# Down matrices of the experts issued from ScalarE's DMA queue instead of SyncE's

## What was changed

The down matrices' waits and issues leave SyncE's body and stand at the end of ScalarE's body, after the work on the extra blocks. The conditions, the sizes, the slots and the semaphores are the same; SyncE still issues the up matrices. The first loads of the four slots, made before this stage, are not touched.

```diff
@@ experts, sync
                         stand_alone(sp)
                         load_up(sp, t, expert_at(it + 1, 2 * i + c), 2 * i + c)
-                    sp.wait_ge(yy_mm, n + 1)
-                    stand_alone(sp)
-                    for c in range(2):
-                        load_down(sp, t, expert_at(it + 1, 2 * i + c), 2 * i + c)
             loops(sp, body)
@@ experts, scalar
                     evict(n + 1, (i + 1) % PW)
                 for c in range(2):
                     extra(act, first[c], first[c + 1], step)
+                if within(fixed, PW):
+                    act.wait_ge(yy_mm, n + 1)
+                    stand_alone(act)
+                    for c in range(2):
+                        load_down(act, t, expert_at(it + 1, 2 * i + c), 2 * i + c)
 
             evict(0, 0)
             turned_extra(1)
```

## What the kernel has to compute

```python
D_MODEL, N_EXPERTS, TOP_K, D_EXPERT = 1024, 64, 8, 256

def routed_experts(h, idx, wts, w1, w3, w2):
    ...
    def expert_group(args):
        tok, wt, e = args
        xb = h_pad[tok]
        hid = jax.nn.silu(xb @ w1[e]) * (xb @ w3[e])
        return (hid @ w2[e]) * wt[:, None]
    ...

def channel_sublayer(x, shift, scale, gate, w_router, e_bias, w1, w3, w2, ws1, ws3, ws2, ln_g, ln_b):
    ...
    idx, wts = route(h, w_router, e_bias)
    y = (jax.nn.silu(h @ ws1) * (h @ ws3)) @ ws2 + routed_experts(h, idx, wts, w1, w3, w2)
    return post_norm(x, gate * y.reshape(B, S, D), ln_g, ln_b)
```

## Baseline

| | |
|---|---|
| median of 3 runs | 1379.59 us (1376.73 to 1379.78) |
| the profiled execution | 1377.32 us, its span 1375.5 us |
| mean granted TensorE clock | 0.916 |
| TensorE matmul busy | 1045.7 us (76%) |
| VectorE busy | 444.5 us (32%) |
| ScalarE busy | 237.9 us (17%) |
| GpSimd busy | 213.5 us (16%) |
| DMA moved | 349.67 MB, mean 254 GB/s over the span |
| expert matrices, SyncE's queue | 192 issues of 1024.0 KB |

### Its profile

How to read it: one execution, slowest core, us unless ns; L and a number is a source line. 1 busy time by engine, 2 the same in 40 slices (tenths; PEclk the granted TensorE clock), 3 DMA queues, 4 the chain that set the end, 5 groups by cost and what they waited for, 6 DMA issues and landing times.

```text
span 1375.5 us, 23639 instructions
## 1 busy us (share of the span) xinstructions
PE 1045.7 (76%) x8381; PEld 667.6 (49%) x8382; DVE 444.5 (32%) x838; ACT 237.9 (17%) x473; POOL 213.5 (16%) x368
## 2 busy tenths in 40 slices
PE   3289999997677499948677777777786787856865
PEld 2287777875566244443344444344443344423432
DVE  4323232334954111777611111111111112111118
ACT  1122122233555200010110111011110111000111
POOL 0001121100000000000222222222231232322211
PEclk9999999998689799958799899889998999988988
DMA  8565867552026395059196799987999978899955
GB/s 292 138 227 196 297 207 259 186 174 83 1 93 231 120 299 154 16 187 360 38 353 247 274 341 396 377 307 278 382 374 396 359 294 294 315 390 395 409 216 213
DMA packets 98651, 349.67 MB, mean 254 GB/s; under 512 B 15141, under 2 KB 20453, under 8 KB 73886
## 3 DMA queue, kind: packets, MB, share of 16 engines
q1 hardware_dynamic: 83006, 315.56, 62.9%
q0 software_dynamic: 13856, 30.13, 6.8%
q10 hardware_dynamic: 1728, 3.15, 0.6%
HBM read 331.25 MB, written 29.59 MB: 262 GB/s over the span
## 4 chain that ended last, share of the span: by engine, by line
PE 24%; DMA 17%; issue 6%; DVE 2%; SPq 1%; POOL 1%; ACT 0%; POOLq 0%; DVEq 0%; ACTq 0%
DMA W<-w 9%; PE PS L1647 8%; DMA hT<-h_rows,ixo 7%; PE PS L1662 6%; PE PS L1678 4%; PE PS L1703 3%; PE PS L1653 1%; PE PS L1717 1%; PE PS L1635 1%; PE PS L1693 0%; DMA W<-expert_rows 0%; SPq L1211 0%; PE PS L1670 0%; DVE hido L1773 0%; SPq L1541 0%
## 5 line engine op out<-in xcount | busy, mean ns | idle before, releaser
L1647 PE MATMUL PS<-W,XT 128*32 128x256 f32 x2048 | 132.5, 416 | 56.3 <-DMA W<-w 32.0
L1647 PEld LDWEIGHTS PS<-W,XT 128*32 128x32 f32 x2048 | 81.3, 120 | 122.5 <-issue 99.5
L1662 PE MATMUL PS<-W,XTo 128*64 128x256 f32 x1216 | 140.2, 383 | 0.0
L1662 PEld LDWEIGHTS PS<-W,XTo 128*64 128x64 f32 x1216 | 93.5, 138 | 44.5 <-issue 11.2
L428 DVE TENSOR_TENSOR w_lo<-raw,w_hi 128x2048 fp32r<-128x2048 f32 x26 | 59.5, 2289 | 146.6 <-ACT w_hi L390 146.6
L1678 PE MATMUL PS<-W,hidTo 128*64 128x512 f32 x304 | 86.3, 691 | 16.4 <-DVE hidTo L1776 10.8
L361 PE MATMUL PS<-w_hi,u_hi 128*128 128x512 f32 x240 | 95.7, 399 | 0.2 <-DVE w_lo L428 0.2
L361 PE MATMUL PS<-w_hi,u_lo 128*128 128x512 f32 x240 | 94.8, 395 | 0.0
L361 PE MATMUL PS<-w_lo,u_hi 128*128 128x512 f32 x240 | 94.7, 395 | 0.0
L1703 PE MATMUL PS<-W,hidT 128*32 128x512 f32 x512 | 66.3, 637 | 26.5 <-issue 23.2
L1768 DVE TENSOR_TENSOR hid<-sg,PS 64x256 f32<-64x256 f32 x32 | 19.7, 614 | 180.1 <-ACT sg L1732 180.1
(11 more groups left out here) (334 smaller groups left out, 1534.6 us busy)
## 6 DMA issues: line engine op xcount, KB each, us to landing
W<-w SPq DMA_DIRECT2D x192, 1024.0 KB
raw<-w_in SPq DMA_DIRECT2D x26, 1024.0 KB, 9.6
oaT<-w_ada SPq DMA_DIRECT2D x8, 1536.0 KB, 7.7
W<-expert_rows SPq DMA_DIRECT2D x24, 512.0 KB, 13.0
obT<-w_ada SPq DMA_DIRECT2D x8, 512.0 KB, 8.1
kc<-cache_k_diff SPq DMA_DIRECT2D x8, 512.0 KB, 4.8
vc<-cache_v_diff SPq DMA_DIRECT2D x8, 512.0 KB, 3.7
Wa<-p_a SPq DMA_DIRECT2D x4, 1024.0 KB, 12.1
```

Of the source, the lines that this page charges most:

```text
L1647: mm = pe.matmul(PS[64 * h + 32 * c:64 * h + 32 * c + 32, UP_B + i, 0:F], XT[:, i, k, 32 * c:32 * c + 32], t.W13[:, 2 * i + c, h, k], star ...
L1662: mm = pe.matmul(PS[64 * h:64 * h + 64, XH_B, 0:F], XTo[:, k], t.W13[:, slot, h, k], start=k == 0, stop=k == KD - 1)
```

## Measured

Change in run time: +1.6%.

The changed kernel took 1401.02 us (median of 5 runs, 1388.52 to 1401.93), the kernel before 1378.92 us (median of 5, 1373.24 to 1379.78). The ratio is 1.0157, with a 95% interval of 1.0123 to 1.0191: slower by 22 us. The profiled execution of the changed kernel was its fastest, 1388.52 us; a second profile, shown with the experiments, is of one that took 1400.07 us.

What follows compares the result with a forecast made beforehand. The experts' path was taken to alternate between TensorE's waits for up matrices and, with many extra blocks, TensorE and the gathers. Late up matrices (+10 to +17 us) plus gathers (0 to +4 us) gave about +13 us: 1392 us, range 1378 to 1408 us.

Steps and rivals of the forecast that it cites:

- the mis-sized step: Experts' stage: +10 to +17 us for late up matrices and 0 to +4 us for gathers, summed to about +13 us.
- the delay is paid once for each stretch that ends in a drained queue, three or four times 3.3 to 5 us: Experts' stage: up matrices land later by sharing engines with down matrices; +10 to +17 us over three or four stretches.
- Within the last backlog nothing is added: Inside a saturated stretch of the experts' stage, the delay of up matrices does not add up; no further cost.
- ScalarE's new wait and issues are free: Experts' stage: no cost on the path, since ScalarE already waits for TensorE's next up product, 306.5 us in 28 waits.
- the gathers of token rows meet a second weight queue, 0 to +4 us: Extra blocks in the experts' stage: gathers, already 29.9 us of waits, meet a second weight queue; estimated 0 to +4 us.
- in the last backlog the last up matrices land where the down matrices ended, +3.3 us: End of the experts: last up matrices land at about 1307.3 us instead of 1304.0 us, +3.3 us.
- The rival, fuller engines and up matrices that no longer queue behind the down matrices of the pair before (1369 us): Experts' stage: a third of TensorE's 30.6 us waits for up matrices goes, giving 1369 us; chance of faster 0.14.

Runs made afterwards that it cites:

- the single queue with the late issue alone: Kernel before, all in SyncE's queue, with each pair's second expert's up matrices issued later but still ahead of the down matrices; 1389.19 us, ratio 1.0077.

## Looking back

### Why the prediction was right, and why its size was low

The predicted time was 1392 us, the measured median 1401.02 us, inside the range of 1378 to 1408 us. The sign and the mechanism were right; the sum was +13 us where 22 us were measured.

**The main cause.** The change lets a pair's down matrices overtake its up matrices, which TensorE needs first. In one queue the 4 MB of up matrices landed ahead of the 2 MB of down matrices. In two queues, with both backlogged, each got the same share: 2.03 MB and 2.02 MB in 10 us, where one queue had moved 3.76 MB. TensorE's idle time ahead of the up products rose from 56.3 to 73.1 us in one profile and to 70.7 us in a second. The runs show that it is the order that costs: with one of the two down matrices on ScalarE's queue the loss was 10.6 us instead of 24.5 us against the same runs of before, and with everything in SyncE's one queue, moving 2 MB of up matrices from ahead of the down matrices to behind them, at the same time of issue, cost 38.1 us (1389.19 to 1427.25 us). With ScalarE's new wait and two tiny transfers added, and all weights left on SyncE's queue, the kernel took 1377.90 us against 1375.78 us before, a ratio of 1.0002, so ScalarE's part is not the cause. The second of the two profiles is of an execution near the median, and 22.1 us longer than the one of before: 13.0 us of that are idle time of TensorE and 9.1 us slower products, whose tie to the order is not shown (see the mis-sized step).

**Forecast: the delay is paid once for each stretch that ends in a drained queue, three or four times 3.3 to 5 us.** Right as to the places, only in part as to the sizes. By the starts of the pairs' up products, the changed kernel falls behind the kernel before at three waits for weights: in one profile by 3.5 us at about 866 us, 4.0 us between 1018 and 1057 us and 6.7 us at 1232 us, 14.2 us in sum; in the other by 6.8, 2.7 and 7.3 us at the same pairs. Within the last backlog nothing is added, as forecast: in the first of these profiles the changed kernel was 5.1 us late when it began, 11.8 us late at its first wait for weights and 10.6 us late at its last up products. A fourth step, 3.9 us before 1001 us, is not of this kind: a wait for gathered rows lasted 3.55 us instead of 2.23 us, and the products behind it ran at half of the clock. At about 912 us the same thing befell the kernel before, and the changed one gained 4.6 us. Steps of this kind, in both directions, stand beside the payments for weights, and the two profiled spans differ by 11.2 us.

The Trainium skill, "DMA: Bandwidth & Descriptors", section "Queues, rings and completion order", states that each DMA engine goes round the queues that have work, one packet at a time. The equal shares of 48.9% and 48.7% agree with it. The same page of the Trainium skill, section "Issuing engines are not separate DMA queues", states that issuing from several engines saves only the sequencer's time for the issue; the two queues' 4.05 MB in 10 us beside 3.76 MB of one, both at a DMA share near 1.0, show no second set of engines either.

**Forecast: ScalarE's new wait and issues are free.** Right. With them alone added, the ratio of 1.0002 has an interval of 0.9977 to 1.0028, and VectorE waited 180.0 us for the SiLU against 180.1 us.

**Forecast: the gathers of token rows meet a second weight queue, 0 to +4 us.** The low end, in sum: TensorE waited 33.3 us for the rows of extra blocks before, 32.3 and 33.5 us in the two profiles after.

**Forecast: in the last backlog the last up matrices land where the down matrices ended, +3.3 us.** They did become the last to arrive: their products started at 1314.72 us, and the DMA share in 1310 to 1320 us was 0.33, while before, transfers ran on for some 3 us behind the up matrices. But this backlog cost 5.5 us from its beginning to its last up products, and not 3.3 us.

**The step that was mis-sized: the sum held waits alone, and priced them low.** It put slower products at nothing, without a reason. In the profiled execution of 1400.07 us TensorE was idle for 13.0 us more than in the kernel before, which is the +13 us forecast, and busy for 9.1 us more with the same products (1054.8 against 1045.7 us), together the 22.1 us between the spans. So the missing term is 9.1 us there; in the profiled execution of 1388.52 us it was 1.6 us beside 9.6 us of idle time. The waits had been added up low as well: three or four payments of 3.3 to 5 us make 10 to 20 us and not 10 to 17 us, and with 0 to 4 us for the gathers the middle is 17 us and not 13 us. That +13 us met the idle time is therefore partly luck.

The slower products are a matter of the clock: at about 1135 us of the slower profile the 16 down products of a pair took 3.64 us, in the faster one 1.92 us, and the granted clock there was 0.50 and 1.00, which is 1.2 and 2.4 GHz. Whether they follow from the change is open. No long wait stands ahead of that drop. A longer wait for weights did not bring slower products either: after 10.98 us of idle the 64 up products took 4.98 us, and in the kernel before, after 4.27 us, 6.46 us (3.66 us at the full clock). One later profile of the changed kernel, against one of the kernel before, is all that shows the 9.1 us. Where the order was changed more strongly, in one queue, the slower products came in two profiles of two (1066.5 and 1067.7 us busy against 1042.4 us) and made 25.3 of the 38.1 us, so there they do follow from the order, though by which step is open too.

**The rival, fuller engines and up matrices that no longer queue behind the down matrices of the pair before (1369 us).** It did not happen. The queue before already kept the engines at a share near 1.0 where it was backlogged, and the waits it should have cut grew from 32.0 to 56.2 us.

### What to carry to other kernels

Splitting this stream of loads over two queues gave up its order: while both were backlogged, each got half, and the load that was needed first paid for the one that could wait. Before moving loads to another engine's queue, look at whether SyncE's issues ever wait for anything but the buffers, and whether the DMA share is near 1.0; where, as here, the engines are full and the issue isn't late, keep one queue in the order of need. Give a forecast of added waits a term for slower matmuls too, with a wide range: it was 1.6 and 9.1 us in the two profiles of the changed kernel, and 25.3 us where a single queue was reordered. Read that term from the matmuls' busy time.

### What was not expected of the hardware

The mean granted clock of a run does not say what the clock costs. The kernel before had 0.916 with 1045.7 us of matmul busy time, and the single queue with the late issue alone had 0.901 with less, 1042.4 us, for the same 8381 matmul records. In the first 640 us the kernel before and the slower profile of the changed kernel had 0.93 and 0.89, with 505.8 us busy in both.

The lower clock came and went at the same place from one profile to the other, beside a small difference in a wait. After a wait of 2.23 us for gathered rows the next products ran at a granted clock of 1.00, after one of 3.55 us at the same place at 0.52, and 3.9 us were lost. At another place of the same traces waits of 3.51 and 1.27 us did the same the other way round. So two profiles can drift apart by some 4 us, and back, at places where no weights are waited for. The wait alone is not the rule: in the slower profile of the changed kernel the clock fell at about 1132 us, behind a wait of 1.14 us.
